# Eight-core hybrid decoder layer: main rows and their values ahead of the prefix, and the prefix in four blocks of 256

### What is the reference?

```python
def rmsnorm(x, w):
    xf = x.astype(jnp.float32)
    y = xf * lax.rsqrt(jnp.mean(xf * xf, axis=-1, keepdims=True) + EPS)
    return (y * w.astype(jnp.float32)).astype(x.dtype)
...
def gla(q, k, v, log_a, s0):
    """Gated linear attention, exact per-token recurrence evaluated in chunks.
    q, k, log_a: (B, T, H, DK); v: (B, T, H, DV); s0: (B, H, DK, DV).
    Returns o (B, T, H, DV) float32 and the final state (B, H, DK, DV)."""
    f32 = jnp.float32
    bn, t, h, dk = q.shape
    dv = v.shape[-1]
    c = min(t, CHUNK_B)
    n = t // c
    qc = q.astype(f32).reshape(bn, n, c, h, dk) * (dk ** -0.5)
    kc = k.astype(f32).reshape(bn, n, c, h, dk)
    vc = v.astype(f32).reshape(bn, n, c, h, dv)
    cum = jnp.cumsum(log_a.astype(f32).reshape(bn, n, c, h, dk), axis=2)
    q_in = qc * jnp.exp(cum)
    k_in = kc * jnp.exp(-cum)
    k_out = kc * jnp.exp(cum[:, :, -1:] - cum)
    decay = jnp.exp(cum[:, :, -1])
    mask = jnp.tril(jnp.ones((c, c), dtype=bool))
    scores = jnp.where(mask, jnp.einsum('bnihd,bnjhd->bnhij', q_in, k_in), 0.0)
    o_intra = jnp.einsum('bnhij,bnjhe->bnihe', scores, vc)

    def step(s, inp):
        q_i, k_o, v_i, dec = inp
        o = jnp.einsum('bihd,bhde->bihe', q_i, s)
        s = dec[..., None] * s + jnp.einsum('bjhd,bjhe->bhde', k_o, v_i)
        return s, o

    xs = (jnp.moveaxis(q_in, 1, 0), jnp.moveaxis(k_out, 1, 0),
          jnp.moveaxis(vc, 1, 0), jnp.moveaxis(decay, 1, 0))
    s_fin, o_inter = lax.scan(step, s0.astype(f32), xs)
    o = o_intra + jnp.moveaxis(o_inter, 0, 1)
    return o.reshape(bn, t, h, dv), s_fin
...
def mixer_layer(x, mk, mv, s0, norm_w, w_in, a_vnorm_w, a_ws, a_bs,
                b_wa, b_ba, b_onorm_w, w_out):
    bn, t, _ = x.shape
    h = rmsnorm(x, norm_w)
    proj = h @ w_in
    a_u, a_v, a_g, b_q, b_k, b_v, b_r, b_g, x_q, x_g = jnp.split(proj, split_points(), axis=-1)
    a_vn = rmsnorm(a_v, a_vnorm_w)
    a_o = spatial_gating(a_u.reshape(bn, t, H_A, HD_A), a_vn.reshape(bn, t, H_A, HD_A),
                         a_ws, a_bs).reshape(bn, t, D_A)
    log_a = jax.nn.log_sigmoid((b_r @ b_wa + b_ba).astype(jnp.float32)) / GATE_TAU
    o_b, s_new = gla(b_q.reshape(bn, t, H_B, DK_B), b_k.reshape(bn, t, H_B, DK_B),
                     b_v.reshape(bn, t, H_B, DV_B), log_a.reshape(bn, t, H_B, DK_B), s0)
    o_b = rmsnorm(o_b, b_onorm_w).astype(x.dtype).reshape(bn, t, D_B)
    o_x = memory_attention(x_q.reshape(bn, t, H_X, HD_X), mk, mv).reshape(bn, t, D_X)
    branches = jnp.concatenate([a_o * jax.nn.silu(a_g),
                                o_b * jax.nn.silu(b_g),
                                o_x * jax.nn.silu(x_g)], axis=-1)
    y = x + branches @ w_out
    return y, a_vn, s_new.astype(x.dtype)
```

### What was edited?

All nine main tiles come first, and the prefix tiles after them. The two value slabs are loaded at the very start, and the values of a tile are multiplied as soon as it is transposed. The prefix then runs in four blocks of 256 rows, with one set of three `preT` buffers and the gates' buffers shared by all blocks; the row products, the main keys, the initial state and the queries follow. Normalised main and prefix rows share the eight buffers of `x_tok`. The query slab is loaded earlier, the first two memory slabs right after the initial state and ahead of the second cross-query slab. The buffers move accordingly. The diff, cut to its core:

```diff
-PB = [(0, 512), (512, 256), (768, 256)]
-PRE_ROWS = (4, 5, 6, 7, 2, 3, 0, 1)
-
-KP_GROUPS = [((0, 1), (2,)), ((0, 1, 2),), ((0, 1, 2),)]
+PRE_ROWS = (6, 7, 4, 5, 2, 3, 0, 1)
+ROW_BUF = (0, 1, 2, 3, 4, 5, 0, 1, 2, 3, 4, 5, 3, 4, 5, 3, 4)
+ROW_PREV = {6: 0, 7: 1, 8: 2, 9: 3, 10: 4, 11: 5, 12: 9, 13: 10, 14: 11, 15: 12, 16: 13}
+V_ORDER = ((0, 0), (0, 1), (0, 2), (0, 3), (1, 0), (1, 1), (1, 2), (1, 3), (0, 4), (1, 4), (0, 5), (1, 5), (0, 6), (1, 6), (0, 7), (1, 7), (0, 8), (1, 8))
...
-SLABS = {"q": ("in", C_BQ, 384, 1, ("M_mm", 15)), "v0": ("in", C_BV, 384, 2, ("M_mm", 15)),
-         "v1": ("in", C_BV + 384, 384, 3, ("M_mm", 15)), "x0": ("in", C_XQ, 384, 0, ("k_mm", "m", 2, 2)),
-         "x1": ("in", C_XQ + 384, 384, 1, ("q_mm", 2, 2)), "kv0": ("kv", 0, 384, 2, ("v_mm", 0, 7)),
-         "kv1": ("kv", 384, 384, 3, ("v_mm", 1, 7)), "kv2": ("kv", 768, 256, 0, ("xq_mm", 2, 2)),
...
-    TILES = [(dr["xpre"], t) for t in PRE_ROWS] + [(dr["xp"], t) for t in range(8)] + [(dr["xs"], 0)]
+    TILES = [(dr["xp"], t) for t in range(8)] + [(dr["xs"], 0)] + [(dr["xpre"], t) for t in PRE_ROWS]
...
+        x_tok = sb("x_tok", [128, 8, D], BF16)
+        ex_p = [sb(f"ex_p{i}", [128, 256], F32) for i in range(2)]
+        gtl1 = sb("gtl1", [128, 384], F32)
...
+        preT = [sb(f"preT{i}", [128, 16, 256], BF16) for i in range(3)]
...
+            def value(half, t):
+                pe.wait_ge(S["hT"], at("hT", t, 1))
+                b = take(("v", half, t))
+                tok(b, hT, tile_of(t), wv[half], 0, 384, "v_mm", half, t)
+                held[b] = ("vb", half, t)
...
-            for i in range(4):
-                warm(12)
-                rows_tr(i)
-            warm(6)
...
+            def kp_tr(b):
+
+                pe.wait_ge(S["kout"], at("kout", "p", b, 2))
+                free(f"T{b % 2}")
+                for t in range(2):
+                    for c in range(3):
+                        at0 = (t * 3 + c) * 128
+                        ins = pe.transpose(out=T[b % 2][:, at0:at0 + 128], in_=kout_p[b % 2][:, c, t * 128:(t + 1) * 128], identity=ident[:])
+                ins.then_inc(S["kp_tr"], up("kp_tr", b))
+                held[f"T{b % 2}"] = ("kob_p", b)
...
+            warm(12)
+            rows_tr(0)
+            warm(12)
+            rows_tr(1)
+            warm(12)
+            wv = [slab("v0")]
+            value(0, 0)
+            value(0, 1)
+            rows_tr(2)
+            value(0, 2)
+            rows_tr(3)
+            value(0, 3)
+            pe.wait_ge(S["w3a"], at("w3a", "v1"))
+            wv.append(slab("v1"))
+            value(1, 0)
+            value(1, 1)
+            value(1, 2)
+            rows_tr(4)
+            value(1, 3)
+            for t in range(4, 8):
+                value(0, t)
+                rows_tr(t + 1)
+                value(1, t)
+            rows_tr(9)
+            value(0, 8)
+            rows_tr(10)
+            value(1, 8)
+            banks(0, 1, 2)
+            gate_ring["banks"] = [3, 4, 5]
             pe.wait_ge(S["w_r"], at("w_r"))
-            pe.wait_ge(S["cdma"], last("cdma"))
-
-            def kp_tr(b):
-
-                pe.wait_ge(S["kout"], at("kout", "p", b, 2))
-                t0, n = PB[b]
-                for j, cs in enumerate(KP_GROUPS[b]):
-                    tb = (j + b) % 2
-                    free(f"T{tb}")
-                    for t in range(n // 128):
-                        for i, c in enumerate(cs):
-                            at0 = (t * len(cs) + i) * 128
-                            ins = pe.transpose(out=T[tb][:, at0:at0 + 128], in_=kout_p[:, c, t0 + t * 128:t0 + (t + 1) * 128], identity=ident[:])
-                    ins.then_inc(S["kp_tr"], up("kp_tr", b, j))
-                    held[f"T{tb}"] = ("kob_p", b, j)
-
+            rows_tr(11)
             decay("p", 0)
-            rows_tr(4)
-            warm(4)
+            rows_tr(12)
+            pe.wait_ge(S["bwa"], at("bwa"))
             z("p", 0)
-            rows_tr(5)
             keys("p", 0, 0)
+            rows_tr(13)
+            keys("p", 0, 1)
             decay("p", 1)
-            keys("p", 0, 1)
-            rows_tr(6)
+            keys("p", 0, 2)
             z("p", 1)
-            keys("p", 0, 2)
-            rows_tr(7)
             keys("p", 1, 0)
+            rows_tr(14)
             keys("p", 1, 1)
+            kp_tr(0)
+            rows_tr(15)
             decay("p", 2)
             keys("p", 1, 2)
-            kp_tr(0)
             z("p", 2)
-            rows_tr(8)
             keys("p", 2, 0)
-            rows_tr(9)
+            rows_tr(16)
             keys("p", 2, 1)
+            kp_tr(1)
             keys("p", 2, 2)
-            kp_tr(1)
-            rows_tr(10)
+            decay("p", 3)
+            keys("p", 3, 0)
+            z("p", 3)
+            keys("p", 3, 1)
+            kp_tr(2)
+            keys("p", 3, 2)
...
-            pe.wait_ge(S["kob_p"], at("kob_p", 1, 0))
-            banks(0, 1, 2)
-            gate_ring["banks"] = [3, 4, 5]
+            pe.wait_ge(S["kob_p"], at("kob_p", 2))
+            banks(3, 4, 5)
+            gate_ring["banks"], gate_ring["next"] = [0, 1, 2], 0
             for k in range(3):
                 m_part(k, 0, 6)
-                if k == 1:
-                    kp_tr(2)
+            kp_tr(3)
             decay("m", 0)
-            rows_tr(11)
-            pe.wait_ge(S["kob_p"], at("kob_p", 2, 0))
+            pe.wait_ge(S["kob_p"], at("kob_p", 3))
             for k in range(3):
                 m_part(k, 6, 8)
             z("m", 0)
             for k in range(3, 16):
                 m_part(k, 0, 8)
-                if k in (4, 6, 8, 10, 12):
-                    rows_tr(12 + (k - 4) // 2)
-                if k == 8:
-                    decay("m", 1)
-                if k == 9:
-                    z("m", 1)
-                if k == 14:
-                    decay("m", 2)
-
-            z("m", 2)
+                if k in (4, 11):
+                    decay("m", 1 + k // 11)
+                if k in (5, 12):
+                    z("m", 1 + k // 12)
...
             for c, b in main_blocks():
                 keys("m", b, c)
-            w = slab("q")
-            for c, b in main_blocks():
-                t0, n = TB[b]
-                bq = take(("q", b, c))
-                feat(bq, 128, hT, t0, n, w, c * 128, "q_mm", b, c)
-                held[bq] = ("qin", b, c)
-            wv = [slab("v0"), slab("v1")]
...
-            for half in range(2):
-                for t in (8, 0, 1, 2, 3, 4, 5, 6, 7):
-                    b = take(("v", half, t))
-                    tok(b, hT, tile_of(t), wv[half], 0, 384, "v_mm", half, t)
-                    held[b] = ("vb", half, t)
-            for i in (17, 18):
-                rows_tr(i)
+            w = slab("q")
+            for j, (c, b) in enumerate(main_blocks()):
+                t0, n = TB[b]
+                bq = take(("q", b, c))
+                feat(bq, 128, hT, t0, n, w, c * 128, "q_mm", b, c)
+                held[bq] = ("qin", b, c)
+                if j in (3, 5):
+                    rows_tr(17 + (j - 3) // 2)
...
+            load("v0")
+            pool.dma_start(out=W[3][:, 0:12, :], in_=wview["in"][:, 0:12, C_BV + 384:C_BV + 768]).then_inc(S["w3a"], up("w3a", "v1", by=16))
+            pool.dma_start(out=W[3][:, 12:16, :], in_=wview["in"][:, 12:16, C_BV + 384:C_BV + 768]).then_inc(S["w3"], up("w3", "v1", by=16))
...
+            for i in range(17):
+                rows(i)
+                if i == 6:
                     for c in range(3):
                         pool.dma_start(out=wk[c][:], in_=dr["w_k"][c]).then_inc(S[f"wk{c}"], up(f"wk{c}", by=16))
-                rows(i)
-            for i in range(8, 17):
-                rows(i)
-            for name in ("q", "v0", "v1"):
-                load(name)
-            for c, b in main_blocks():
+                if i == 15:
+                    pool.wait_ge(S["xsb"], at("xsb", 15))
+                    load("q")
...
+            load("kv0")
+            load("kv1")
...
+                if i in ROW_PREV:
+                    sp.wait_ge(S["xsb"], at("xsb", ROW_PREV[i]))
...
+            for i in range(1, 4):
+                load_rows(i)
...
+            sp.dma_start(out=bwa[:], in_=dr["bwa"]).then_inc(S["bwa"], up("bwa", by=16))
+            sp.dma_start(out=ws_f[:], in_=dr["wsT"]).then_inc(S["ws"], up("ws", "t", by=16))
+            sp.dma_start(out=wss_f[:], in_=dr["wsTs"]).then_inc(S["ws"], up("ws", "s", by=16))
+            sp.wait_ge(S["w3a"], at("w3a", "v1"))
+            for i in range(4, 17):
+                load_rows(i)
...
```

More of the change, by code:

```diff
@@ L185, in program @@
[L185 to L188, removed]
+        x_tok = sb("x_tok", [128, 8, D], BF16)
+        ex_p = [sb(f"ex_p{i}", [128, 256], F32) for i in range(2)]
+        gtl1 = sb("gtl1", [128, 384], F32)
+        assert place["at"] <= W0
+        area(BR0 + 28672)
+        ident_f = sb("ident_f", [128, 128], F32)
```

(158 more changed lines are left out.)

278 lines of the change are left out of this document (88 added, 190 removed).

### What does the profiler show before the change?

How to read it: one execution, slowest core, us unless ns; L and a number is a source line. 1 busy time by engine, 2 the same in 40 slices (tenths; PEclk the granted TensorE clock), 3 DMA queues, 4 the chain that set the end, 5 groups by cost and what they waited for, 6 DMA issues and landing times.

```text
span 690.7 us, 12984 instructions; the slowest of 8 cores (678.8 to 690.7 us)
## 1 busy us (share of the span) xinstructions
PE 640.5 (93%) x4821; PEld 379.2 (55%) x4821; DVE 274.7 (40%) x510; ACT 219.6 (32%) x477; POOL 176.5 (26%) x261
## 2 busy tenths in 40 slices
PE   4788798999999999999899898999999999999995
PEld 2345655566666568555456565666655544444442
DVE  0466668744100202433134534246325563343334
ACT  3456566532114112211125434353412211111122
POOL 4634245430002223221044434162321100000001
PEclk8998889999999999999999999999999999999998
DMA  8993340599800898999955499399999423354333
GB/s 201 314 240 124 122 152 33 68 183 176 153 4 0 138 158 124 208 195 218 193 114 107 84 142 157 75 129 141 185 221 177 80 85 121 134 201 153 122 123 121
DMA packets 62093, 98.04 MB, mean 142 GB/s; under 512 B 2640, under 2 KB 47440, under 8 KB 57296
## 3 DMA queue, kind: packets, MB, share of 16 engines
q0 software_dynamic: 48528, 44.17, 46.0%
q1 hardware_dynamic: 13504, 53.04, 22.7%
HBM read 125.49 MB, written 15.89 MB: 205 GB/s over the span
## 4 chain that ended last, share of the span: by engine, by line
PE 74%; DMA 9%; ACT 4%; issue 4%; DVE 4%; POOL 3%; SPq 1%; DVEq 0%; ACTq 0%; POOLq 0%
PE P L343 31%; PE P L780 18%; PE P L349 15%; DMA ss<-S0f 4%; DMA S0f<-s 3%; DMA xf<-xpre 2%; PE P L478 2%; PE T L367 1%; PE P L399 1%; POOL x_tok L1450 1%; ACT xsb L808 1%; POOL xsb L1450 1%; PE P L763 1%; PE P L526 1%; DVE preT L1088 1%
## 5 line engine op out<-in xcount | busy, mean ns | idle before, releaser
L343 PE MATMUL P<-hT,W 128*128 128x384 bf16 x1392 | 238.1, 328 | 4.2 <-ACT branchT L871 3.9
L343 PEld LDWEIGHTS P<-hT,W 128*128 128x128 bf16 x1392 | 133.8, 98 | 93.2 <-issue 11.0
L780 PE MATMUL P<-wo,branchT 128*128 128x512 bf16 x576 | 124.7, 379 | 0.0
L349 PE MATMUL P<-W,hT 128*128 128x384 bf16 x576 | 95.2, 326 | 0.0
L780 PEld LDWEIGHTS P<-wo,branchT 128*128 128x128 bf16 x576 | 56.2, 98 | 67.7
L349 PEld LDWEIGHTS P<-W,hT 128*128 128x128 bf16 x576 | 55.7, 98 | 37.1 <-issue 0.2
L871 ACT ACTIVATE branchT<-P 128x384 bf16<-128x384 f32 x48 | 23.4, 490 | 103.4 <-PE P L343 97.5
L1397 DVE TENSOR_TENSOR ysl<-P,xres 128x512 f32<-128x512 f32 x36 | 24.9, 692 | 74.7 <-PE P L780 74.3
L1065 ACT ACTIVATE xres<-ysl 128x2048 f32<-128x2048 f32 x8 | 15.3, 1910 | 94.9 <-DVE ysl L1397 94.9
L1434 POOL DMA_DIRECT2D W<-w_in x14 | 16.5, 1182 | 64.5 <-PE P L343 51.5
L1439 POOL TENSOR_SCALAR nms<-nss 128x1 f32<-128x1 f32 x19 | 4.5, 238 | 102.5 <-ACT mxsb L808 43.7
(11 more groups left out here) (192 smaller groups left out, 802.3 us busy)
## 6 DMA issues: line engine op xcount, KB each, us to landing
W<-w_in POOLq DMA_DIRECT2D x13, 1536.0 KB, 21.6
xf<-xpre SPq DMA_DIRECT2D x8, 1024.0 KB, 19.1
xf<-xp SPq DMA_DIRECT2D x8, 1024.0 KB, 5.3
wo<-w_out POOLq DMA_DIRECT2D x4, 2048.0 KB, 43.7
xres<-xp SPq DMA_DIRECT2D x8, 1024.0 KB, 4.8
yp<-ysl SPq DMA_DIRECT2D x8, 1024.0 KB, 4.0
S0f<-s SPq DMA_DIRECT2D x16, 288.0 KB, 9.0
ss<-S0f SPq DMA_DIRECT2D x16, 288.0 KB, 8.4
```

The costliest lines, as they stand in the source:

```text
L343: ins = pe.matmul(P[b][0:m, 0:n], lhsT=w[:, k, c0:c0 + m], rhs=act_T[:, k, t0:t0 + n], start=(k == 0), stop=(k == 15))
L349: ins = pe.matmul(P[b][:, 0:n], lhsT=act_T[:, k, t0:t0 + 128], rhs=w[:, k, c0:c0 + n], start=(k == 0), stop=(k == 15))
L780: ins = pe.matmul(P[b][:, 0:512], lhsT=branchT[:, k, t * 128:(t + 1) * 128], rhs=wo[q][:, k, :], start=(k == 0), stop=(k == 15))
```

### What were the times without the change?

| | before |
|---|---|
| time, median of 3 runs | 685.2 us (683.76 to 689.03) |
| the profiled execution: span of the slowest core, core 2 | 690.7 us |
| spans of all 8 cores | 678.8 to 690.7 us |
| TensorE busy | 640.5 us (93%) |
| VectorE, ScalarE, GpSimd busy | 274.7, 219.6, 176.5 us |
| longest chain: share of TensorE, of DMA | 74%, 9% |
| software queue: bytes, share of the DMA engines' span | 44.17 MB, 46.0% |
| hardware queue: the same | 53.04 MB, 22.7% |

### What was predicted before the run?

Ahead of the main keys the kernel was taken as short of tiles, not of TensorE. Less non-work won 5 us, clock 3 us, lost slack cost 1 to 2 us: net about 6.5 of 685.2 us, predicted 679 us, range 668 to 693.

### Faster or slower?

Run time went up by 2.1%.

The changed kernel takes 702.0 us (two runs of 701.1 and 703.0 us; two further ones, in which the cores of a die or of both showed a clock of 0.80 to 0.89, are left out) against 685.2 us. The ratio is 1.021, with a 95% interval of 1.013 to 1.029; the plain quotient of the two times, 1.025, lies in it. It is slower, where 679 us were forecast.

A forecast was written before the change was run, and what follows sets the result against it.

The forecast's parts named there:

- 41 us in which TensorE does no useful work: Ahead of the main keys: new non-work of 25, 3 and 13 us, against 45.8 us before, so 5 us won.
- TensorE is short of tiles ahead of the main keys: Until the main keys start, normalising, turning and gating limit TensorE; 45.8 of 128.0 us are no work.
- the level at which they would cost nothing: Start of the main keys at which moving the 47.0 us of values breaks even: 128.0 + 47.0 = 175.0 us.
- the first value matmul comes at 27 us: At the start, the first slab shares DMA with four row tiles, 12.4 us; 25 us before the first value matmul are non-work.
- the second slab is nearly covered, 3 us: In the values' stage, the second value slab comes at about 38 us and costs 3 us of non-work.
- behind it a row tile costs 3.1 us of DMA against 6 us of TensorE: Behind the second value slab, rows load faster than TensorE uses them, so there is no wait.
- the prefix's four gate chains: In the prefix, now last, gate chains are exposed; four gaps, partly filled by other work, cost 13 us together.
- The 17.5 us from which the gaps were estimated: Before the change, time taken to lie between the last prefix decay projection's end and the last prefix transposes.
- a denser stretch lifts the granted clock, 3 us won: Ahead of the main keys, denser TensorE work should lift the granted clock from 0.92, winning 3 us.
- the slabs behind the queries lose slack, 1 to 2 us: Behind the queries, two memory slabs queue ahead of the second cross-query slab, losing 1 to 2 us.

### Why was the prediction wrong?

The main cause of the measured 2.1%: placing the nine main tiles first delays the prefix, whose chain of normalising, gating and transposing is what feeds TensorE, and the values laid into the gap fill only half of it. With the tiles in the new order but the values left behind the main keys, the kernel took 4.3% more than before, and the main keys started 31.3 us late for the same work; the early values gave 15.8 us of that back. (The new order comes with the prefix in four blocks and with shared buffers, and what each of these costs was not tested apart.)

The step of the prediction that failed is its account of the time ahead of the main keys. It allowed 41 us in which TensorE does no useful work, and 52.0 us were measured on core 2 (186.6 us less 134.6 us of work); and it expected 3 us back from a higher clock, where the same work took 5.4 us more.

The 15.5 us that remain, means over the 8 cores, are two losses in the new stages:

- The values' stage, 9.5 us. Before, the first prefix decay projection started at 32.7 us with 4 tiles transposed. After, it started at 96.4 us with 12 transposed and the values, 47.0 us of matmuls before, done; at 0.9 us for the transposes of a tile, level would have been 32.7 + 47.0 + 8 x 0.9 = 86.9 us. TensorE stood idle until the first slab landed at 31.3 us with two tiles transposed, met two waits of 2.2 us for tiles transposed in its own order just ahead of their use, and multiplied behind each gap at low clock. With only the third and fourth tile squared and transposed ahead of the first values, the stage ended 8.1 us earlier and the kernel was 1.1% slower than before instead of 2.1%.
- The prefix, 6.0 us. From that projection to the main keys it took 89.1 us against 90.3 - 8 x 0.9 = 83.1 us. TensorE waited 6.9 us for the last prefix tile, whose square stood behind the third block's softplus in ScalarE's order. With this tile handled earlier on three engines the stretch took 83.9 us, 5.2 us less.

With both reorderings (and warm-up products, which alone changed the ratio from 1.021 to 1.020) the kernel was level with before, at 1.001 (0.998 to 1.004), and the main keys started 12.2 of the 15.5 us earlier. The pair without warm-up products was not run. So order and not work lost the time: with no wait among them and at the upper clock, a product of the values took 2.62 us, against 2.61 us before. Even so nothing was won: the main keys still started 3.3 us behind the level at which the moved values cost nothing.

Step by step, what the prediction had said, and what was found:

- That TensorE is short of tiles ahead of the main keys: right. The 47.0 us that moved, and the level at which they would cost nothing, were the right account. But it was made on core 2, the slowest, where the main keys started at 128.0 us before. The eight cores started them at 120.2 to 128.0, 123.0 us in the mean, and the result was then taken off the median time of 685.2 us, while core 2's span was 690.7 us. This mixing of bases alone was 5.5 us too favourable.
- That the first value matmul comes at 27 us: it was 31.2 us. The rate of a slab was read rightly (153 GB/s before, 148 GB/s after). The second slab was not to blame, as issuing it 20 us later left the first values at 31.2 to 32.6 us. What held the first slab back these 4 us stays open.
- That the second slab is nearly covered, 3 us: no wait for it shows at all. In its place stood 4.3 us for transposed tiles, which the prediction had not looked for, though the diff shows both transposes directly ahead of their use.
- That behind it a row tile costs 3.1 us of DMA against 6 us of TensorE, so that nothing waits: right, 6.1 us a tile from 61.7 us on.
- That the prefix's four gate chains (projection, softplus, scan, exponential, keys) leave four gaps of 13 us together: mis-sized, and less than half of it by the gate chain. The waits from the prefix up to the main keys came to 18.2 us on core 2, of which 10.2 us were for row tiles, among them the largest (6.9 us). The 17.5 us from which the gaps were estimated were also misread: they began at the end of the last gate projection of the prefix, not of its last decay projection. That one ended at 67.1 us, 23.1 us ahead of the last transposes, as this line of the kernel before shows:

```profile
66.45 0.62 PE L390 MATMUL P<-preT,rw 128*32 128x256 bf16 x16 [2.13 <-DVE preT L1088]
```

- That a denser stretch lifts the granted clock, 3 us won: this failed outright. With its warm-up TensorE was busy for 77% of the time up to the main keys before, and for 78% after. The granted clock up to the main keys was 0.91 on core 2, against 0.92 before. The work took 144.9 - 10.3 = 134.6 us where the same work at the old rate is 82.2 + 47.0 = 129.2 us: 5.4 us lost where 3 were expected back. The values alone took 7.2 us more; all the rest took 1.8 us less.
- That the slabs behind the queries lose slack, 1 to 2 us: nothing of it shows; from the main keys on the kernel was 2.1 us faster.

On core 2, the main keys were expected at 129.2 + 41 - 3 = 167.2 us and came at 186.6 us. The 19.4 us between are 4.1 us of later first values, 1.3 and 5.2 us in waits, 8.4 us by the clock's term (3 + 5.4), and 0.4 us not traced. The mixed bases come on top where core 2 is set against the medians.

The clock behind a gap is seen in these windows of the changed kernel, core 2 (us, busy us of TensorE, its weight loads, VectorE, ScalarE, GpSimd, then clock, DMA share, GB/s):

```profile
24.00:28.00 4.00, 0.00 (x0) 0.00 (x0) 0.00 (x0) 0.00 (x0) 0.00 (x0) 0.76 1.18 145
28.00:32.00 4.00, 0.77 (x3) 0.44 (x4) 0.00 (x0) 0.00 (x0) 0.00 (x0) 0.50 1.18 151
32.00:36.00 4.00, 4.00 (x15) 1.83 (x13) 0.00 (x0) 0.00 (x0) 0.00 (x0) 0.50 1.19 155
36.00:40.00 4.00, 3.99 (x34) 2.61 (x32) 0.35 (x1) 1.29 (x3) 0.00 (x0) 0.96 1.13 152
```

TensorE idles from 21.4 to 31.2 us; the clock falls to 0.50, the lower level of 1.2 GHz, and is back at the upper level of 2.4 GHz within 36 to 40 us. In the four microseconds at 0.50 it finishes 15 matmuls, later 34 in the same time. The Trainium skill, TensorE: Matmul & The Clock Gate, section Part 1: The HAM clock gate, says the same: the array's clock is halved by default, and activity releases it. The trace agrees: 0.50 behind the gap, and 1.00 from 72 to 80 us, where TensorE is busy throughout.

The same page of the Trainium skill, section Why this matters for your kernels, asks that TensorE not sit idle for long between bursts of matmuls. Here even the short waits lowered the clock, as filling only the long gap showed: 44 more warm-up products gave 1.4 us at the main keys and nothing in the time that can be measured, as two short waits right behind it were left. On a core whose clock was at 1.00 up to the first of them, that wait of 2.2 us, behind 1.1 us of transposes, was followed by a clock of 0.59 and a product of 4.30 us in place of 2.61. Where those two waits were taken out without any warm-up, 8.0 us were won.

The Trainium skill, Trainium Kernel Development and Optimization, section Key Constraints, says that transfers issued by SyncE and by GpSimd run on the same 16 DMA engines and interleave. The trace agrees: the first slab, issued by GpSimd at 1.6 us, landed 29.4 us later beside four row tiles issued by SyncE, and the share of the engines stood at 1.03 to 1.18 from 8 to 40 us.

### What carries over to other kernels?

Work that is moved into idle time fills it only where its own inputs are there: list, for the moved products, the weights and every tile at the moment of use, and walk the order of each in-order engine for them. A transpose placed directly ahead of the product that reads it costs its trip through VectorE each time (2.2 us here), and a square placed on ScalarE behind a softplus that itself waits for TensorE comes back as a wait of TensorE. Take a sum over stages on several cores, not on the slowest alone, before it is set against a median of the whole kernel.

### What did the runs show that was not expected?

- Short waits cost more than their length. Seven value products took 24.4 us with one gap of 9.8 us ahead of them and two waits of 2.2 us among them, 21.2 us with no wait among them and idle stretches of 3.0 and 4.1 us ahead, and 18.4 us with those filled by warm-up.
- The gains of the two reorderings add up at the main keys (8.0 and 4.4 us alone, 12.2 us together).
- The order of the tiles, with the prefix in four blocks, cost more than the early values gave back: 31.3 us against 15.8 us at the main keys, though the work ahead of them was the same.
